# Modulation units multiplied in four column strips of TensorE

### What does this kernel compute?

```
mod_ctx = einsum('d,dk->k',   silu(c_ctx), w_mod) + b_mod     # 1024 -> 6144
mod_lat = einsum('bd,dk->bk', silu(c),     w_mod) + b_mod
shift1, scale1, gate1, shift2, scale2, gate2 = split(mod, 6)
hn = rmsnorm(x, g_norm_mix) * (1 + scale1) + shift1
proj = hn @ w_in                          # u_pool, u_lru, u_gate, 512 columns each
mix  = [pool mixer(u_pool); gelu(u_gate) * (rg_lru_fwd + rg_lru_bwd)(conv(u_lru))]
x += gate1 * mix @ w_out
x += gate2 * expert_choice_moe(rmsnorm(x, g_norm_ffn) * (1 + scale2) + shift2)   # 16 experts
```

### Which lines change?

The silu columns are put into a zeroed tile `silu_w` of 32 columns, and chunk k of a unit is multiplied on the 32 columns of the array that begin at 32 * (k % 4), into the 32 partitions of PSUM of the same number. Two chunks are summed in each strip. The sum over the four strips is made when the rows are turned: the transpose becomes a product with `fold`, a 128x2 tile that has a one in each strip. This is done for the first 8 units and for the even ones of the other 16; the odd ones stay on VectorE, whose buffer `part` becomes single. The strips of the even units go to PSUM bank 7, ScalarE copies them to `strip_rows` (two buffers), and slots of `raw` are released accordingly.

```diff
@@ -147,6 +149,9 @@
         spread = sb("spread", [CAP_C, P])
         row_data = sb("row_data", [CAP_C, 2 * NE])
         g_part, i_part = sb("g_part", [P, NE]), sb("i_part", [P, NE], u32)
+        fold = sb("fold", [P, 2])
+        with ExitStack() as over:
+            silu_w = sb("silu_w", [P, KC, COLS], stack=over)
         g2_cols, g2_part = sb("g2_cols", [P, P]), sb("g2_part", [P, P])
 
 
@@ -162,7 +167,7 @@
         junk0 = sb("junk0", [P, D], stack=x_in_stack)
         rows_in = sb("rows_in", [P, P], stack=x_in_stack)
         rows_st = sb("rows_st", [8, P], stack=x_in_stack)
-        mod_rows = sb("mod_rows", [2, NMOD1 * UW], stack=x_in_stack)
+        mod_rows = sb("mod_rows", [P, NMOD1 * UW], stack=x_in_stack)
         x_in_stack.close()
 
         lru = ExitStack()
@@ -181,7 +186,8 @@
         inv = sb("inv", [P, NG, NI], stack=lru)
         w_gates = sb("w_gates", [P, 2, 2, LC, P], stack=lru)
         w_p = sb("w_p", [P, NG, P], stack=lru)
-        part = sb("part", [P, 2, 2, UW], stack=lru)
+        part = sb("part", [P, 2, UW], stack=lru)
+        strip_rows = sb("strip_rows", [P, 2, UW], stack=lru)
         gelu = up
         mod_cols = box[0][:, PH * GRID_W - 8 * KC:]
         mod_turned = box[1][0:8 * KC, PH * GRID_W - P:]
@@ -269,6 +277,15 @@
 
         SMALL = 16 * 12
         END_STEP = 4
+        def in_strips(u):
+            return u % 2 == 0
+
+        def strips_to(u):
+            return sum(in_strips(v) for v in range(u + 1))
+
+        def parts_to(u):
+            return sum(not in_strips(v) for v in range(u + 1))
+
         def tile(s):
             return slice(TILES[s] * P, (TILES[s] + 1) * P)
 
@@ -317,8 +334,10 @@
                 kind, u = units[n]
                 if kind == "mod" and u < NMOD1:
                     sp.wait_ge(mods_done, u + 1)
+                elif kind == "mod" and in_strips(u - NMOD1):
+                    sp.wait_ge(strips_done, strips_to(u - NMOD1))
                 elif kind == "mod":
-                    sp.wait_ge(part_ready, u - NMOD1 + 1)
+                    sp.wait_ge(part_ready, parts_to(u - NMOD1))
                 else:
                     sp.wait_ge(job_done, 1 + max(JOB[(x, k)] for x, a in IN_CHUNK.items() for k in range(4)
                                                  if (a + k) // 2 == u))
@@ -444,6 +463,12 @@
 
             for job in order:
                 if job[0] == "M":
+                    u = job[1]
+                    if in_strips(u):
+                        act.wait_ge(strips_done, strips_to(u))
+                        if u >= 4:
+                            act.wait_ge(mods_done, NMOD1 + u - 3)
+                        act.activation(strip_rows[:, u // 2 % 2, :], ps[:, 7, 0:UW], ACT.Copy).then_inc(strips_read, 1)
                     continue
                 j = JOB[job]
                 kind, k = job[0], job[1]
@@ -528,7 +553,8 @@
             out_weight_high(1)
             act.wait_ge(gelu_used, LC)
             act.wait_ge(job_read, NJOBS)
-            act.wait_ge(part_ready, NMOD2)
+            act.wait_ge(part_ready, parts_to(NMOD2 - 1))
+            act.wait_ge(strips_done, strips_to(NMOD2 - 1))
             mixer_high(0)
             out_weight_high(2)
             out_weight_high(3)
@@ -783,9 +809,16 @@
                 dve.wait_ge(dve_step, steps[0])
 
             dve.memset(ones[:, :], 1.0).then_inc(ones_ready, 1)
+            dve.memset(silu_w[:, :, :], 0.0).then_inc(silu_wide, 1)
             dve.wait_ge(vecs_turned, 2)
             dve.tensor_copy(vecs[:, :], ps[:, 7, 0:P]).then_inc(vecs_ready, 1)
             dve.tensor_copy(states[:, :], ps[:, 7, P:P + 8]).then_inc(vecs_ready, 1)
+            dve.wait_ge(silu_ready, 1)
+            dve.wait_ge(silu_wide, 1)
+            dve.tensor_copy(silu_w[:, :, 0:2], silu_c[:, :, :]).then_inc(silu_wide, 1)
+            dve.wait_ge(ident_loaded, 16)
+            dve.tensor_reduce(fold[:, :], ident[:, :].rearrange("p (j c) -> p c j", c=COLS)[:, 0:2, :], AX.X, ALU.add)\
+               .then_inc(fold_ready, 1)
             dve.wait_ge(vecs_ready, 2)
             for t in range(NT):
                 dve.wait_ge(rstd_ready, t + 1)
@@ -820,7 +853,7 @@
 
             for u in range(0, NMOD1, 2):
                 dve.wait_ge(mods_done, u + 2)
-                dve.tensor_copy(mod_rows[:, u * UW:(u + 2) * UW], ps[0:2, u // 2, :]).then_inc(mod_rows_ready, 1)
+                dve.tensor_copy(mod_rows[:, u * UW:(u + 2) * UW], ps[:, u // 2, :]).then_inc(mod_rows_ready, 1)
             dve.wait_ge(mod1_turned, 1)
             add_bias(0, 2 * NMOD1)
             one_plus_scale(SCALE1, "g_mix").then_inc(mod1_ready, 1)
@@ -898,7 +931,7 @@
                     dve.wait_ge(mods_done, NMOD1 + u - 1)
                 for k in range(KC):
                     for s in range(2):
-                        w, dst = raw[:, slot(n), k, :], part[:, u % 2, s, :]
+                        w, dst = raw[:, slot(n), k, :], part[:, s, :]
                         if k == 0:
                             ins = dve.tensor_scalar(dst, w, silu_c[:, k, s:s + 1], None, ALU.mult)
                         else:
@@ -918,44 +951,36 @@
                 dve.tensor_tensor(w_lo[:, u, :, :], raw[:, slot(OUT0 + u), :, :], w_hi[:, u, :, :].bitcast(f32),
                                   ALU.subtract).then_inc(w_out_lo, 1)
 
-            modulate(0)
             modulate(1)
             dve.wait_ge(job_done, KC)
             link(dve.memset(up[:, 0:UL], 0.0))
             link(dve.memset(up[:, UL + N_LAT:UC], 0.0))
             dve.memset(up[:, UC + N_CTX:T + 6], 0.0).then_inc(up_ready, 1)
             conv(0)
-            modulate(2)
             modulate(3)
             conv(1)
             scan(0, 0)
-            modulate(4)
             scan(0, 1)
             modulate(5)
             scan(1, 0)
             pooling(3)
-            modulate(6)
             conv(2)
             scan(1, 1)
             modulate(7)
             conv(3)
             scan(2, 0)
-            modulate(8)
             pooling(2)
             scan(2, 1)
             modulate(9)
             scan(3, 0)
             pooling(1)
-            modulate(10)
             gated(0)
             scan(3, 1)
             pooling(0)
             modulate(11)
             gated(1)
-            modulate(12)
             modulate(13)
             gated(2)
-            modulate(14)
             modulate(15)
             out_weight_low(0)
             gated(3)
@@ -1199,28 +1224,50 @@
             pe.transpose(ps[:, 7, P:P + 8], rows_st[:, :], ident[0:8, 0:8]).then_inc(vecs_turned, 1)
 
 
-            pe.wait_ge(silu_ready, 1)
+            pe.wait_ge(silu_wide, 2)
             for u in range(NMOD1):
                 n = UNIT[("mod", u)]
                 pe.wait_ge(loaded[slot(n)], loads(n))
                 for k in range(KC):
-                    ins = pe.matmul(ps[0:2, u // 2, (u % 2) * UW:(u % 2 + 1) * UW], silu_c[:, k, :], raw[:, slot(n), k, :],
-                                    start=(k == 0), stop=(k == KC - 1))
+                    a = k % STRIPS * COLS
+                    ins = pe.matmul(ps[a:a + COLS, u // 2, (u % 2) * UW:(u % 2 + 1) * UW], silu_w[:, k, :],
+                                    raw[:, slot(n), k, :], start=(k < STRIPS), stop=(k >= KC - STRIPS))
                 ins.then_inc(mods_done, 1)
+            pe.wait_ge(fold_ready, 1)
             for ch in range(2 * NMOD1):
                 pe.wait_ge(mod_rows_ready, ch // 4 + 1)
-                ins = pe.transpose(ps[:, 6, 2 * ch:2 * ch + 2], mod_rows[:, ch * P:(ch + 1) * P], ident[0:2, 0:2])
+                ins = pe.matmul(ps[:, 6, 2 * ch:2 * ch + 2], mod_rows[:, ch * P:(ch + 1) * P], fold[:, :],
+                                start=True, stop=True)
             ins.then_inc(mod1_turned, 1)
 
             def modulate(u):
 
-                pe.wait_ge(part_ready, u + 1)
-                for i in range(2):
-                    for s in range(2):
-                        col = 2 * (2 * (NMOD1 + u) + i) + s
-                        ins = pe.matmul(ps[:, 6, col:col + 1], part[:, u % 2, s, i * P:(i + 1) * P], ones[:, 0:1],
+                if in_strips(u):
+                    pe.wait_ge(strips_read, strips_to(u))
+                    for i in range(2):
+                        col = 2 * (2 * (NMOD1 + u) + i)
+                        ins = pe.matmul(ps[:, 6, col:col + 2], strip_rows[:, u // 2 % 2, i * P:(i + 1) * P], fold[:, :],
                                         start=True, stop=True)
+                else:
+                    pe.wait_ge(part_ready, parts_to(u))
+                    for i in range(2):
+                        for s in range(2):
+                            col = 2 * (2 * (NMOD1 + u) + i) + s
+                            ins = pe.matmul(ps[:, 6, col:col + 1], part[:, s, i * P:(i + 1) * P], ones[:, 0:1],
+                                            start=True, stop=True)
                 ins.then_inc(mods_done, 1)
+
+            def strips(u):
+
```

(14 more changed lines are left out.)

### What does the profiler show before the change?

The page is one execution under the profiler, slowest core; times in us unless marked ns, Lnnn a source line. Parts: engine busy times, 40 slices in busy tenths (PEclk is TensorE's granted clock), DMA queues, the critical chain, the costliest instruction groups (busy, mean ns, idle before and its releaser), DMA issues.

```text
span 1367.9 us, 20116 instructions
## 1 busy us (share of the span) xinstructions
PE 1230.2 (90%) x8261; PEld 1079.0 (79%) x8261; DVE 495.3 (36%) x914; ACT 267.8 (20%) x527; POOL 197.8 (14%) x229
## 2 busy tenths in 40 slices
PE   5899688999899911999999999999999999999992
PEld 1465354556688811999999999999999999999992
DVE  2458999898646996010100101001001011010023
ACT  4306335441433210011001001001001001100122
POOL 2123340310011100010110110110010011011022
PEclk9999899999999955999999999999999999999997
DMA  9813211212633291789988998998998998998954
GB/s 326 277 41 120 93 59 34 92 62 77 232 109 123 99 357 52 232 243 290 300 251 281 282 277 277 280 278 253 302 283 245 299 291 249 287 300 248 291 162 169
DMA packets 251892, 291.43 MB, mean 213 GB/s; under 512 B 5968, under 2 KB 239648, under 8 KB 251472
## 3 DMA queue, kind: packets, MB, share of 16 engines
q1 hardware_dynamic: 239736, 255.95, 57.7%
q0 software_dynamic: 10592, 30.19, 8.6%
q10 hardware_dynamic: 1528, 4.81, 0.9%
HBM read 267.29 MB, written 23.63 MB: 213 GB/s over the span
## 4 chain that ended last, share of the span: by engine, by line
PE 58%; POOL 0%; ACT 0%; DVE 0%; DMA 0%; issue 0%; POOLq 0%; ACTq 0%; DVEq 0%
PE ps L1393 55%; PE ps L1353 1%; PE ps L1364 1%; PE ps L1355 1%; DMA x_c<-h_rows,gi_ctx 0%; ACT junk L603 0%; POOL rstd L640 0%; POOL out_dram L767 0%; PE ps L1370 0%; DVE o_c L1134 0%; DVE o_l L1142 0%; DVE x_l L1183 0%; ACT junk L616 0%; POOL rstd L641 0%; ACT junk L619 0%
## 5 line engine op out<-in xcount | busy, mean ns | idle before, releaser
L1393 PE MATMUL ps<-xt,raw 128*128 128x144 f32 x3072 | 384.4, 287 | 0.9 <-ACT xt L585 0.9
L1393 PEld LDWEIGHTS ps<-xt,raw 128*128 128x128 f32 x3072 | 381.1, 191 | 1.0 <-issue 1.0
L1393 PE MATMUL ps<-hid,more 128*128 128x144 f32 x2048 | 255.1, 287 | 0.0
L1393 PEld LDWEIGHTS ps<-hid,more 128*128 128x128 f32 x2048 | 251.7, 190 | 0.4
L1253 PE MATMUL ps<-h_t,raw 128*128 128x384 f32 x576 | 199.0, 508 | 23.7 <-ACT r_a L503 21.5
L1253 PEld LDWEIGHTS ps<-h_t,raw 128*128 128x128 f32 x576 | 113.5, 199 | 107.0 <-ACT r_a L503 26.1
L1108 DVE TENSOR_TENSOR hid<-ps,gate_s 128x288 f32<-128x288 f32 x64 | 29.3, 458 | 399.4 <-PE ps L1393 399.4
L1393 PE MATMUL ps<-xt,more 128*128 128x144 f32 x1024 | 128.1, 286 | 0.0
L1393 PEld LDWEIGHTS ps<-xt,more 128*128 128x128 f32 x1024 | 126.5, 190 | 0.0
L906 DVE SCALAR_TENSOR_TENSOR part<-raw,silu_c,part 128x256 f32<-128x256 f32 x224 | 123.4, 626 | 0.0
L1137 DVE SCALAR_TENSOR_TENSOR o_part<-ps,sg_ctx,g_part 128x128 f32<-128x128 f32 x15 | 5.3, 351 | 293.9 <-PE ps L1370 293.9
(11 more groups left out here) (253 smaller groups left out, 1075.7 us busy)
## 6 DMA issues: line engine op xcount, KB each, us to landing
more<-in_w_exp_down_dram SPq DMA_DIRECT2D x64, 1024.0 KB, 5.0
raw<-in_w_exp_gate_dram SPq DMA_DIRECT2D x48, 1024.0 KB, 7.5
raw<-in_w_exp_up_dram SPq DMA_DIRECT2D x48, 1024.0 KB, 8.4
raw<-in_w_mod_dram SPq DMA_DIRECT2D x24, 1024.0 KB, 11.6
more<-in_w_exp_gate_dram SPq DMA_DIRECT2D x16, 1024.0 KB, 5.8
more<-in_w_exp_up_dram SPq DMA_DIRECT2D x16, 1024.0 KB, 5.1
raw<-in_w_in_dram SPq DMA_DIRECT2D x6, 1024.0 KB, 7.1
y_rows<-x POOLq DMA_DIRECT2D x9, 512.0 KB, 5.1
```

The costliest lines, as they stand in the source:

```text
L1393: ins = pe.matmul(ps[:, j % BANKS, i * CAP:(i + 1) * CAP], e_unit(j)[:, c, i * P:(i + 1) * P], src[:, c, :], start=(c == 0), stop=(c == KC ...
```

### How fast was the old version?

| | |
|---|---|
| median of three runs | 1370.21 us (1369.68 to 1370.34) |
| the profiled execution, its own time | 1369.72 us |
| its span in the trace | 1367.9 us |
| mean granted TensorE clock | 0.949 |
| TensorE busy | 1230.2 us (90%) |
| VectorE busy | 495.3 us (36%) |
| ScalarE busy | 267.8 us (20%) |
| GpSimd busy | 197.8 us (14%) |
| chain that ended last, share of the expert products (L1393) | 55% |

### Faster or slower?

New time over old: 0.9916, so faster.

The changed kernel took 1357.11 us (median of 4 runs, 1356.29 to 1358.03) against 1370.28 us for the kernel before on the same chip (4 runs, 1369.68 to 1370.58): 13.2 us less by the two medians. The ratio is given as 0.9916 with a 95% interval of 0.9897 to 0.9935, which is 9 to 14 us. I had forecast 1342 us.

The account below looks back on a forecast made before the run. It took the first stage to become bound by unit 7's arrival, and the mixer by work handed round among VectorE, ScalarE and TensorE, with the expert stage unchanged: 1370.2 - 7 - 21 = 1342 us, range 1328 to 1357.

Parts of the forecast that it names:

- The first stage was to give 7 us: First eight modulation units: bound by TensorE before, by unit 7's arrival at about 40 us after; 7 us less.
- with the last unit, copy and fold behind it, ScalarE starts near 44 us: End of the first stage: ScalarE starts on x near 44 us instead of 51, all of it on the path.
- A term of -7: The first stage's share of the forecast sum: 7 us less than the kernel before.
- The mixer was to give 21 us: From 62 to 345 us, where VectorE, ScalarE and TensorE hand work round: 21 us less expected.
- 28 of idle time: Mixer: TensorE idle 28 us before products by h_t and gates, mostly until ScalarE, behind a scan, has emptied a bank.
- 12 of lower clock: Mixer: perhaps 12 us more that TensorE could give from running at low clock.
- 6 to 12 for the strips: Mixer: strips add 6 to 12 us to TensorE, 24 if they don't overlap.
- what was taken off for ScalarE's chain: Mixer: ScalarE's chain of sigmoid, tanh, exponential and root was said to stay between scans; no size given.
- 56 us for seven of fourteen: Mixer: VectorE's modulation costs 113.0 us for fourteen units; seven go, some 56 us, not all of it counting.
- The strongest way to a slower kernel: Strips don't overlap, run at low clock, and ScalarE's reads delay the gate chain: about 1384 us; slower given 0.04.

### Why was the prediction wrong?

The direction was right and the size was not: 28 us less were forecast, 13.2 came (1357.11 us after, 1370.28 before, ratio 0.9916, interval 0.9897 to 0.9935), at the upper edge of the range of 1328 to 1357 us and 0.1 us beyond it.

The main cause of the measured gain is VectorE's part of the modulation where it stood beside GpSimd's window sums and ahead of a scan. Unit 6 of the sixteen (counted from 0) took 19.6 us there instead of 6.2, and held up a convolution, the scan behind it, ScalarE's gate chain and with it TensorE. With this one unit alone moved to strips the kernel took 1362.75 us against 1369.04, 6.3 us of the 13.2. With GpSimd's sums on the grid cut to one addition in each direction in both kernels, the change was worth 6.0 us (1348.69 against 1342.67) instead of 13.2. So about half of the gain is shown to be this; the rest is read from the timelines.

Step by step:

- The first stage was to give 7 us, as the strips let the last unit be ready at the pace of the transfers. Up to there it nearly held: the last unit arrived at 42.2 us (about 40 forecast), its strips took 1.9 us (1 to 2 forecast), and it was multiplied at 44.2 us instead of 48.7. The step that failed is "with the last unit, copy and fold behind it, ScalarE starts near 44 us": some 4 us were allowed from the arrival to ScalarE's start, with no price for the fold, and it took 11.0 us. The fold's 32 records took 7.0 us (the transposes before took 1.24), the first turns of x 3.85 us instead of 2.18, and ScalarE started at 53.2 us instead of 51.1. A term of -7 was +2.1. With the strips of the first stage alone the kernel took 1369.79 us against 1368.10, a ratio of 1.0014 (1.0002 to 1.0027); with the first stage as before and only the mixer's even units in strips it took 1354.57 us against 1369.04.
- The records of the fold were slow because TensorE stood at its lower clock. In the changed kernel a unit in strips took 1.93 us in this stage and 1.07 us at 64.6 us. With filler products between the units, which kept TensorE busy for 12.2 of the 15 us from 20 to 35 instead of 7.7, the last unit took 1.07 us, ScalarE started at 50.1 us, and eleven records of the fold went into 2 us only once the granted clock had fallen to 0.50; the changed kernel had the same eleven records in 2 us. The granted clock that its trace shows there is 1.00. The Trainium skill, in "TensorE: Matmul & The Clock Gate", section "Seeing it yourself", warns that the clock events of trn2 traces have been observed to be unreliable and should be cross-checked. This trace agrees, with 1.00 beside records at half speed.
- The mixer was to give 21 us. It gave 14.2: from the first product by `h_t` to the pool mixer's output 272.9 us before (64.84 to 337.70) and 258.7 after (66.91 to 325.57). The mis-sized term is TensorE's idle time before the products by `h_t` and the gates, 28.4 us, of which 9.4 went and 19.0 stayed. The 21 us had no sum behind them: 28 of idle time and 12 of lower clock, less 6 to 12 for the strips, are 28 to 34, and what was taken off for ScalarE's chain came from no row. Against the 12 us of lower clock, the products by `h_t` and the gates became 8.6 us shorter (199.0 to 192.4 and 35.0 to 33.0). Of these, 3.0 us are the first product by `h_t` (18.7 to 15.7), which was as short with the strips of the first stage alone; in the kernel before it began at a granted clock of 0.50 (65 to 68 us). The strips cost 8.6 us, within the 6 to 12 forecast, so their overlap held.
- The idle time that stayed is that behind scans slowed by GpSimd's sums, 8.9 us before the product at 156.4 us and 3.8 us before the one at 204.7 us, with 1.7 us of slower product behind each. Unit 4 of the modulation, 22.6 us on VectorE, was gone from the place ahead of the first of them. The scan there still had to wait for ScalarE and started 8.1 us earlier, and it ended only 2.2 us earlier, since it had taken the unit's place beside the sums. With the sums shortened, the changed kernel took 1342.67 us and each of these waits was 1.0 us. The prediction never looked at GpSimd, and it priced all units alike, at 56 us for seven of fourteen; 74 us went from VectorE. A sign stood in the rows it used: a mean of 645 ns for an instruction of the modulation, whose median in the same trace is 479 ns.
- The Trainium skill, in "SBUF — State Buffer", section "Who interferes with whom", states that a VectorE instruction with two SBUF inputs contends with a GpSimd instruction that reads SBUF. This trace agrees: a 128x1152 instruction with two such inputs took 1.36 us alone and up to 5.01 us beside the sums, and an instruction of the modulation, with two as well, 479 ns in the median and up to 4455.
- The strongest way to a slower kernel, strips that don't overlap, did not occur: 16 records of 256 columns took 1.07 us in four strips, where 16 at 0.215 us on two columns took 3.4 us, 3.2 times as long.

That the fold's small products themselves lowered the clock in the run with fillers is read from one trace and was not tested by a run of its own. The remaining 7 us of the gain are spread over smaller steps with losses between them (2.8 us gained from the fourth product to the fifth, 2.8 from the eighth to the ninth, 2.4 from the first to the second) that were not run one by one; their cause is not shown.

### What carries over to other kernels?

When work is taken off an engine, ask which other work slides into its place: if the slot was slow because of a neighbour (here GpSimd's sums beside VectorE), the neighbour slows whatever comes next, and the time saved is what the old work took in the slot less what its successor now loses there. A group whose mean is far above its median (here 645 and 479 ns) is the sign of such a slot, and the unit to move first is the one inside it: one unit of the eight brought almost half. And when a product is made faster than its data arrive, look at the clock of what stands right behind it. Here TensorE idled between the units, and the fold of 32 small records behind them ran at half speed, 7.0 us; the price of such a serial step belongs into the sum.

### What did the runs show of the hardware?

- Four strips of 32 columns overlap in float32, in which each matmul is two records on the same strip: 8 matmuls of 256 columns took 1.07 us at the upper clock and 1.93 us at the lower one.
- Sixteen transposes of 2x128 took 1.24 us; the same turn as products of 128x128 by 128x2 in float32 is 32 records and took 7.0 us at the lower clock, 4.9 us with the clock falling midway.
- The scan too is slowed beside GpSimd's sums: 4.32 us instead of 2.35 for 1024 elements, once in each kernel. Both times the sum beside it ended 2.2 us after the scan began, so the scan got almost nothing done in that time. GpSimd is slowed as well: the same addition of 1024 elements took 3.35 us beside this scan in the kernel before and 2.35 us in the kernel after, where VectorE stood idle.
- The changed kernel's trace shows a granted clock of 1.00 in every window of the first stage, while a unit in strips takes 1.93 us there instead of 1.07, and 11 records of the fold fill 2 us as they do under a granted clock of 0.50 in the run with filler products.
